# Moving the third gate's silu and its multiplications behind the last exponential in the two memory stages of a two-block kernel

## The diff under test

The third gate's silu is taken out of product 16 and put in half 42, ahead of the fourth gate's. The third gate's multiplications are taken out of products 18 to 21 and put behind the loop, ahead of the fourth gate's. The output projection's turn of the 8 mixer chunks waited for three gates; now chunks 0 to 5 wait for two, chunks 6 and 7 for three, and the memory chunks for four as before.

```diff
-    SILU = {1: 0, 2: 1, 16: 2}
+    SILU = {1: 0, 2: 1}
     EXP_DONE = 42
 
-    GATED = {8 + n: (n // NT, n % NT) for n in range(2 * NT)} | {18 + i: (2, i) for i in range(NT)}
+    GATED = {8 + n: (n // NT, n % NT) for n in range(2 * NT)}
...
                         if p in SILU:
-                            n = SILU[p] % 2
-                            if p > 2:
-                                e.wait_ge(*s_evac.at(p + 1))
-                            silu(NT * n, NT * (n + 1))
+                            silu(NT * SILU[p], NT * (SILU[p] + 1))
...
                     if hp == EXP_DONE:
                         e.wait_ge(*s_evac.at(21))
+                        silu(0, NT)
                         silu(NT, 2 * NT - 1)
...
-            for i in range(NT):
-                gating(3, i)
+            for n in (2, 3):
+                for i in range(NT):
+                    gating(n, i)
...
             e.wait_ge(*s_evac.at(0))
             e.wait_ge(*s_fin.at(0))
+            e.wait_ge(*s_gated.at(-2 * NT))
+            rows_turn(e, ymix, NT, 6, 0)
             e.wait_ge(*s_gated.at(-NT))
-            rows_turn(e, ymix, NT, KD, 0)
+            rows_turn(e, ymix[:, :, 6 * P:], NT, 2, 6)
             e.wait_ge(*s_gated.at(0))
             rows_turn(e, ymem, NT, 4, KD)
```

## The computation

```python
for l in range(DEPTH):                       # two layers
    h = rms_norm(x, norm_gain[l])
    cols = h @ w_in                          # mixer columns, q_mem, gate
    mix = dilated_mixer(...) or hgrn2_mixer(...)          # 1024 columns
    mem_out = memory_cross_attention(q_mem, mem, ...)     # 4 heads, 512 columns
    y = jnp.concatenate([mix, mem_out], axis=-1) * jax.nn.silu(gate)   # 1536 columns
    x = x + y @ w_out
```

## Where the time went without the edit

| | |
|---|---|
| median of 3 runs | 3338.55 us (3336.28 to 3343.43) |
| the profiled execution's own time | 3330.64 us |
| its span | 3328.9 us |
| PE busy | 3094.3 us, 93% |
| DVE busy | 1580.7 us, 47% |
| ACT busy | 1205.4 us, 36% |
| chain that ended last | PE 71%, DVE 15%, ACT 7%, issue 4%, DMA 2% |

### Profiler output for the unedited kernel

One profiled execution on the slowest core, in us unless ns is written; L12 is line 12 of the kernel. 1 busy time (PEld: TensorE's weight loads), 2 busy tenths in 40 slices (PEclk: granted clock), 3 DMA queues, 4 the chain that ended last, 5 costly groups with the idle time before them and its releaser, 6 DMA issues.

```text
span 3328.9 us, 48607 instructions
## 1 busy us (share of the span) xinstructions
PE 3094.3 (93%) x19880; PEld 2755.4 (83%) x19880; DVE 1580.7 (47%) x3213; ACT 1205.4 (36%) x2418; POOL 176.5 (5%) x138
## 2 busy tenths in 40 slices
PE   6999999979899988899999999999999899999997
PEld 6989999978777788888788898888887788977776
DVE  5555555454566535555546433322325444343333
ACT  3333333444454434435544422121223444332222
POOL 0000000000000020000000020202102000001111
PEclk9999999989999999999999999999999899999999
DMA  5222222222366752221111012121211100022232
GB/s 144 69 71 63 67 67 67 68 86 75 98 195 195 202 152 81 93 66 39 35 40 51 11 36 73 54 76 51 70 59 55 39 20 20 23 91 81 92 92 76
DMA packets 394284, 253.12 MB, mean 76 GB/s; under 512 B 22096, under 2 KB 379600, under 8 KB 394064
## 3 DMA queue, kind: packets, MB, share of 16 engines
q1 hardware_dynamic: 393424, 246.36, 24.9%
q0 software_dynamic: 640, 3.67, 0.3%
HBM read 247.89 MB, written 2.10 MB: 75 GB/s over the span
## 4 chain that ended last, share of the span: by engine, by line
PE 71%; DVE 15%; ACT 7%; issue 4%; DMA 2%; SPq 1%; DVEq 0%; POOLq 0%; POOL 0%; ACTq 0%
PE proj L393 9%; PE proj L395 9%; PE proj L394 9%; PE scores L393 6%; PE scores L395 6%; PE scores L394 6%; DVE slab_lo L358 2%; ACT slab_hi L351 2%; PE outp L1805 2%; DMA raw<-in_ada_w 2%; PE outp L2103 2%; PE tr L395 1%; PE tr L393 1%; PE tr L394 1%; PE scores L1789 1%
## 5 line engine op out<-in xcount | busy, mean ns | idle before, releaser
L358 DVE TENSOR_TENSOR slab_lo<-raw,slab_hi 128x1536 fp32r<-128x1536 f32 (+2 forms) x272 | 423.7, 1571 | 330.5 <-ACT slab_hi L351 329.8
L393 PE MATMUL proj<-slab_hi,hx_hi 128*128 128x384 f32 (+1 forms) x1576 | 550.4, 349 | 23.8 <-DVE slab_lo L358 13.3
L395 PE MATMUL proj<-slab_hi,hx_lo 128*128 128x384 f32 (+1 forms) x1576 | 528.4, 335 | 0.0
L394 PE MATMUL proj<-slab_lo,hx_hi 128*128 128x384 f32 (+1 forms) x1576 | 527.8, 335 | 0.0
L351 ACT ACTIVATE slab_hi<-raw 128x1536 fp32r<-128x1536 f32 (+2 forms) x272 | 348.3, 1307 | 321.6 <-PE outp L395 140.1
L393 PEld LDWEIGHTS proj<-slab_hi,hx_hi 128*128 128x128 f32 x1576 | 303.4, 193 | 30.0 <-DVE slab_lo L358 14.4
L394 PEld LDWEIGHTS proj<-slab_lo,hx_hi 128*128 128x128 f32 x1576 | 303.5, 193 | 0.2
L395 PEld LDWEIGHTS proj<-slab_hi,hx_lo 128*128 128x128 f32 x1576 | 302.4, 192 | 0.0
L393 PE MATMUL proj<-hx_hi,slab_hi 128*128 128x512 f32 x480 | 196.1, 408 | 1.7 <-issue 0.6
L395 PE MATMUL proj<-hx_hi,slab_lo 128*128 128x512 f32 x480 | 188.0, 392 | 0.0
L394 PE MATMUL proj<-hx_lo,slab_hi 128*128 128x512 f32 x480 | 187.1, 390 | 0.0
(11 more groups left out here) (536 smaller groups left out, 6757.9 us busy)
## 6 DMA issues: line engine op xcount, KB each, us to landing
raw<-in_ada_w SPq DMA_DIRECT2D x96, 512.0 KB, 4.0
raw<-in_ffn_w SPq DMA_DIRECT2D x176, 256.0 KB, 3.4
raw<-in_w_in_a SPq DMA_DIRECT2D x146, 256.0 KB, 3.5
raw<-in_ffn_w SPq DMA_DIRECT2D x24, 768.0 KB, 5.5
raw<-in_w_in_b SPq DMA_DIRECT2D x50, 256.0 KB, 3.5
raw<-in_w_in_ab SPq DMA_DIRECT2D x48, 256.0 KB, 3.5
raw<-in_w_in_a SPq DMA_DIRECT2D x10, 768.0 KB, 4.5
raw<-in_w_in_b SPq DMA_DIRECT2D x10, 768.0 KB, 4.6
```

Source lines behind the costliest of these rows:

```text
L358: e.tensor_tensor(lo, src, hi.bitcast(F32), ALU.subtract).then_inc(*s_lo.up())
L393: e.matmul(dst, lh, rh, start=first, stop=False)
L394: e.matmul(dst, lh, rl, start=False, stop=False)
L395: return e.matmul(dst, ll, rh, start=False, stop=last)
```

## Timing with the edit

About level: a run takes 0.3% less time than it did.

The changed kernel takes 3327.32 us (median of 7 runs, 3325.75 to 3330.79), the one before 3337.52 us (7 runs, 3332.34 to 3343.43). The ratio is 0.997, with a 95% interval of 0.996 to 0.998: 10.2 us faster, where 7.9 were forecast. The time lies inside the range, 3.3 us under the 3330.6.

A forecast was written before the change was run, and what follows sets the result against it. PE, busy 93% of the span, was taken as the bound, stalling 4.62 us a layer behind ACT's silu. Terms -5.62 - 3.67 + 1.4 = -7.9 us gave 3330.6 us from 3338.55; whole range 3323 to 3338.

The forecast's parts named there:

- The shift, 5.62 us: After product 16's copy, ACT's split moves forward 2.81 us a layer without silu and load, so PE restarts earlier; 5.62 us gained.
- The clock behind the stall, 3.67 us: Behind PE's shortened stall the clock stays up, so W to next W takes 2.59 us; gains 2.24 and 1.43 us.
- the second table load: Load ahead of the next exponential also goes; it ran while PE worked at half clock, so no separate gain was counted.
- the rival that adds the load on top, -10.5 us: Second load, ahead of the exponential, was on the path too: 1.28 us more a layer, 3328.1 us in all; chance 6%.
- The clock rival: The shorter stall still costs the clock, leaving only the earlier split less the late silu: -4.2 us, 3334.3 us; chance 20%.
- Product 18, costed at 0: Behind the stall for the fourth gate's second piece, slow in one layer of two; costed at 0, 1.56 us either way.
- The seam, 1.4 us: At the stage's end the moved silu delays ACT's write, the second-last W and the first transpose; cost 0.7 us a layer.
- The multiplications, 0: Third gate's multiplications on DVE behind the loop finish just as wanted; cost 0, up to 2.1 us a layer if late.
- The looser wait, 0: Chunks 0 to 5 waiting for two gates gain nothing, since all chunks stand behind the wait for the last write.
- No drain behind a table load: At product 16 only the load's 1.28 us was counted, not the skill page's further 1.38 us of drain a switch.
- From stretches to the total: The profiled execution lay 7.9 us under the runs' median; that difference was carried over, 3338.55 - 7.9 = 3330.6 us.

The follow-up runs named there:

- the five copies: Changed kernel with five dead copies of 512 columns on ACT between product 16's copy and the weight piece's split; 3345.36 us against 3343.51 for the kernel before.
- the 18 matmuls: Kernel before with 18 dead 128x128 matmuls on PE inside its 4.62 us stall; 3332.91 us against 3337.68, ratio 0.9982.
- the strict wait: Changed kernel with all eight mixer chunks again waiting for three gates; 3332.96 us against 3343.51 for the kernel before, ratio 0.9968.
- the late silu: Third gate's silu at the stage's end; the run without it leaves it out of the changed kernel: 3331.89 us against 3343.51 for the kernel before.
- the tiny silu: Changed kernel with a one-column silu on a dead value after product 16's copy, bringing both table loads back; one run, 3337.16 us.
- the staggered ones: Weight splits of products 16 to 20 moved apart: in the changed kernel 3315.02 us, there with third gate's silu halved 3313.41, in the kernel before 3322.22.
- the long filler: Kernel before with 32 dead 128x128 matmuls on PE in its 4.62 us stall, running 2.4 us past its end; 3335.09 us against 3343.51, ratio 0.9985.
- three copies: Changed kernel with three dead copies of 512 columns on ACT between product 16's copy and the split; one run, 3341.11 us.
- the staggered kernel before: Kernel before with the weight splits of products 16 to 20 moved apart, third gate's silu still in product 16; 3322.22 us against 3337.43, ratio 0.9949.

## Review

### Why the prediction was right, and where it was not

- **The shift, 5.62 us.** Right: the stall went from 4.62 to 1.82 us in both layers, 5.60 us together, and a delay of another kind brought it back.
- **The clock behind the stall, 3.67 us.** Right: 2.59 us from W to W in both layers. It was right too that the second table load gets "nothing of its own". Between the two pieces W of the first layer PE is busy throughout, at a clock of 0.50, with the load in the kernel before (first line) and without it behind the five copies (second line):

```profile
737.19:742.02 4.83, 4.83 (x21) 4.37 (x21) 1.25 (x5) 2.54 (x6) 0.00 (x0) 0.50 0.51 163
```
```profile
739.73:744.56 4.83, 4.83 (x21) 4.54 (x21) 1.25 (x5) 1.43 (x5) 0.00 (x0) 0.50 0.50 163
```

Had the load stayed and only the clock been kept, 0.88 us a layer would be missing, as the 18 matmuls show; the change took out both. So the rival that adds the load on top, -10.5 us, is refuted, though its sum comes near the measured 10.2 us: the fit is luck, since what the forecast lacked is product 18. The clock rival is refuted as well: behind 1.82 us the clock stayed at 1.00 in all eight stretches of four runs of this timing (the changed kernel twice, with the strict wait, without the late silu).
- **Product 18, costed at 0: this is the step that missed.** The prediction said "Nothing in the change decides which layer gets that" and let gains and losses cancel. Before, the first layer's product 18 was slow in two profiles of two and the second layer's in none; after and in its kin it was slow in none of eight. So the change takes 1.56 us off the first layer, in every profile of either kernel, and with the measured terms the sum is -5.60 - 3.67 + 1.34 - 1.56 = -9.49 us against -9.52 in the stretches. The prediction's "1.56 us either way" held the gain, its forecast left it out.
- **The seam, 1.4 us.** Right: from product 21's first matmul to the first transpose it took 772.49 to 777.01 = 4.52 us before and 768.35 to 773.54 = 5.19 after, 0.67 us more; leaving the silu out gives 0.67 and 0.68. Of it 0.44 us shows as idle time ahead of the second-last W, where about 0.6 was forecast.
- **The multiplications, 0.** Right. DVE waits for ACT's last write and multiplies at once, 0.18 us idle, just as the transposes begin:

```profile
773.55 0.56 DVE L1050 TENSOR_TENSOR rows<-rows,l_sgate 128x384 f32<-128x384 f32 x1 [0.18 <-ACT rows L1035]
```

- **The looser wait, 0.** Right, by the strict wait's 41.01 us.
- **No drain behind a table load.** Right: the tiny silu cost 1.81 - 0.28 = 1.53 us, of which 1.28 us is the load and 0.20 the activation. The 1.38 us of drain that the Trainium skill's "ScalarE: Activation LUTs", section "What ACT_TABLE_LOAD costs", adds to each switch has no room in that; a copy of 0.38 us ran ahead of the load, so here the measurement decides.
- **From stretches to the total.** The forecast carried the profiled execution's distance from the median over unchanged, and that was sound: the medians moved by 10.2, 10.5 (strict wait) and 8.0 us. The pair of profiled executions alone, 3.9 us apart, would have misled.

What stays open is what sets the clock behind a stall of 2.3 to 2.6 us. Product 18 stands behind such a stall in all these kernels but the staggered ones. It was slow in two of four stretches of the kernel before, in both layers with the long filler and with three copies, in one of two with five copies, and never with 18 matmuls, with the tiny silu or in the changed kernel. The stall's length doesn't decide it: 2.61 us came out fast in the kernel before and the changed kernel, and slow with the long filler and in the second layer with three copies. The clock right ahead of it tells more. In four stretches it was still at half when the last piece W ahead of the stall began (0.93 to 0.99 us for that W instead of 0.61, stalls of 2.27 to 2.33), and product 18 was slow in all four. In the second layer of the kernel before the clock had fallen as well but was back ahead of that W (0.60 us), and product 18 was fast. Where the clock was up there, it was still slow three times, with the long filler and in the second layer with three copies, so this doesn't decide it alone. The Trainium skill's "TensorE: Matmul & The Clock Gate", section "A second HAM failure mode", warns of a clock that swings when PE idles shortly and often. Part of that is borne out: the second stall brought the clock down in some kernels. But the changed kernel, with stalls of 1.82 and 2.61 us within 10 us, keeps 1.00 over its whole stretch.

### What to carry to other kernels

On an engine that works its queue in order, ask what stands between the copy of a product and the work that the next product needs: 2.8 us there cost up to 5.9 us, since the matmul engine then also ran at half clock for a while. Where one term of a sum is a disturbance seen in one place of two, compare how often it comes back in the same place before calling it chance; it may go or stay with the change. And when the first stall is removed, read the rest of the stretch for its kin: spreading the splits over the pieces of the attention took another 81.97 - 66.58 = 15.4 us off the two stretches, more than the change itself, and brought the total to 0.993 of before where the change alone gave 0.997.

### What the runs showed of the hardware

- What the clock does behind a stall comes back from run to run. Behind 1.82 us it stayed at 1.00 in 8 of 8 stretches; behind 3.34 to 3.38 us it fell in 4 of 4 and behind 4.42 to 4.62 us in 6 of 6. Behind 2.47 us, in the staggered kernel before, it fell in both layers, as this window of it shows (0.60 from 738 to 742); there another wait of 0.67 us follows after 1.1 us of work. A stall of 2.61 us in the second layer of the kernel before and in the changed kernel left it up. The window:

```profile
738.00:742.00 4.00, 3.33 (x16) 2.97 (x15) 2.74 (x5) 1.68 (x6) 0.00 (x0) 0.60 0.42 145
```

- A fall is worth 0.5 to 2.2 us on product 17, the least where a table load shows once the clock is up, and 1.1 to 1.6 us where it reaches product 18.
- A plain float32 matmul of 128 columns shows as two records and takes 0.228 us at full clock (7.31 us for 32 of them); I had counted on less, and so the first filler was too long.
- A table load can hide beside a slow matmul engine. At half clock 4.83 us from W to W stood with it and without it; at full clock it made 0.67 us of wait a layer.
